# Full-height zero-filled operands, row-wise gain loads, and a reordered first stage in a streaming encoder step

**Trace summary.** The page is one execution under the profiler, slowest core; times in us unless marked ns, Lnnn a source line. Parts: engine busy times, 40 slices in busy tenths (PEclk is TensorE's granted clock), DMA queues, the critical chain, the costliest instruction groups (busy, mean ns, idle before and its releaser), DMA issues.

```text
span 1328.5 us, 18308 instructions
## 1 busy us (share of the span) xinstructions
PE 1258.7 (95%) x6808; PEld 1083.8 (82%) x6808; DVE 1005.9 (76%) x1068; ACT 782.1 (59%) x798; POOL 127.0 (10%) x128
## 2 busy tenths in 40 slices
PE   7999999977989999899999999999999999999996
PEld 5899999966878677788888888887887888888885
DVE  3755556389938532588888888888889889888996
ACT  2533345543533212577777777777777777777773
POOL 4312000234520000110000000000000000000110
PEclk9999999988999989699999999999999999999999
DMA  9799952331340043399999999999999999999981
GB/s 254 239 408 400 358 185 81 125 126 64 128 154 10 33 163 126 148 386 387 387 393 383 356 389 380 357 389 380 365 383 352 391 377 358 386 368 344 398 316 39
DMA packets 179050, 374.20 MB, mean 282 GB/s; under 512 B 9697, under 2 KB 49649, under 8 KB 178990
## 3 DMA queue, kind: packets, MB, share of 16 engines
q1 hardware_dynamic: 165086, 335.89, 69.8%
q0 software_dynamic: 9536, 33.06, 6.4%
q10 hardware_dynamic: 4368, 4.47, 1.0%
HBM read 341.14 MB, written 32.25 MB: 281 GB/s over the span
## 4 chain that ended last, share of the span: by engine, by line
PE 80%; DVE 12%; issue 4%; ACT 3%; DMA 1%; SPq 0%; DVEq 0%; ACTq 0%
PE P L631 76%; DVE rstd L1537 2%; DVE w_lo L1749 2%; ACT w_hi L1305 2%; DVE regE L1544 1%; PE P L1047 1%; DVE xl L1757 1%; DVE regC L1551 1%; PE P L843 1%; DVE ring L1522 1%; DVE QS L1546 1%; PE P L648 1%; DMA regD<-in_state_pool 1%; DVE hTl L1778 0%; PE P L1014 0%
## 5 line engine op out<-in xcount | busy, mean ns | idle before, releaser
L1749 DVE TENSOR_TENSOR w_lo<-ring,w_hi 128x2048 fp32r<-128x2048 f32 x264 | 603.7, 2291 | 88.0 <-ACT w_hi L1305 87.2
L1305 ACT ACTIVATE w_hi<-ring 128x2048 fp32r<-128x2048 f32 x264 | 506.1, 1922 | 186.3 <-PE P L631 180.9
L631 PE MATMUL P<-w_hi,xh 128*128 128x512 f32 (+1 forms) x768 | 291.0, 379 | 4.2 <-DVE xl L1757 2.8
L631 PE MATMUL P<-w_hi,xl 128*128 128x512 f32 (+1 forms) x768 | 286.5, 373 | 0.0
L631 PE MATMUL P<-w_lo,xh 128*128 128x512 f32 (+1 forms) x768 | 286.3, 373 | 0.0
L631 PE MATMUL P<-uh,w_hi 128*128 128x288 f32 x656 | 198.9, 303 | 11.0 <-issue 3.7
L631 PE MATMUL P<-uh,w_lo 128*128 128x288 f32 x656 | 195.1, 297 | 0.0
L631 PE MATMUL P<-ul,w_hi 128*128 128x288 f32 x592 | 176.7, 298 | 0.0
L631 PEld LDWEIGHTS P<-w_hi,xh 128*128 128x128 f32 x768 | 145.5, 189 | 29.0 <-issue 2.9
L631 PEld LDWEIGHTS P<-w_hi,xl 128*128 128x128 f32 x768 | 145.3, 189 | 25.7
L631 PEld LDWEIGHTS P<-w_lo,xh 128*128 128x128 f32 x768 | 145.6, 190 | 23.7
(11 more groups left out here) (304 smaller groups left out, 1369.7 us busy)
## 6 DMA issues: line engine op xcount, KB each, us to landing
ring<-in_w_moe_gu SPq DMA_DIRECT2D x176, 1024.0 KB, 7.2
ring<-in_w_moe_down SPq DMA_DIRECT2D x88, 1024.0 KB, 6.8
ring<-in_w_ffn_gu SPq DMA_DIRECT2D x22, 1024.0 KB, 16.5
x_rows<-QS POOLq DMA_DIRECT2D x23, 512.0 KB, 12.0
ring<-in_w_ffn_down SPq DMA_DIRECT2D x4, 2816.0 KB, 11.2
y_rows<-QS POOLq DMA_DIRECT2D x19, 512.0 KB, 21.2
ring<-in_w_kvf SPq DMA_DIRECT2D x4, 2048.0 KB, 8.1
ring<-in_w_q SPq DMA_DIRECT2D x2, 2048.0 KB, 8.9
```

What stands on the lines that cost most here:

```text
L631: return pe.matmul(out, lhsT, rhs, start=start, stop=stop, **kw)
L1305: act.activation(w_hi[:, n % AHEAD, :], piece(n), ACT.Copy).then_inc(S("a_hi"), 1)
L1749: dve.tensor_tensor(w_lo[:, n % AHEAD, :], piece(n), w_hi[:, n % AHEAD, :].bitcast(F32), ALU.subtract)\
```

**Timings so far.**

| | before |
|---|---|
| median of 3 runs | 1330.69 us (1329.77 to 1331.15) |
| profiled execution, its own time | 1330.21 us |
| span of the profile | 1328.5 us |
| mean granted TensorE clock | 0.975 |
| PE busy | 1258.7 us, 95% |
| DVE busy | 1005.9 us, 76% |
| ACT busy | 782.1 us, 59% |
| POOL busy | 127.0 us, 10% |
| chain that ended last | PE 80%, DVE 12%, issue 4%, ACT 3%, DMA 1% |
| line L631 (the helper that issues all products) in that chain | 76% |

**Task.**

```python
def pool_mixer(u, hist, start_pos, w_pool, pool_scale):
    full_f = jnp.concatenate([hist, u], axis=1)
    csum = ...                                   # running sum of full_f
    for g, w in enumerate((2, 4, 8, 16)):
        lo, hi = g * 256, (g + 1) * 256
        win_sum = end[:, :, lo:hi] - csum[:, s0:s0 + n, lo:hi]
        groups.append(win_sum / cnt)
    diff = pooled - u
    y = jnp.einsum('bngc,gce->bnge', diff, w_pool)
    return y * pool_scale, full[:, -15:]

u = rms_norm(h, g_pool_norm); h = h + pool_mixer(u, ...)
u = rms_norm(h, g_ffn_norm[0]); h = h + swiglu(u, w_ffn_gu, w_ffn_down)      # 1024 -> 2816 -> 1024
k, v, logf = shared_kv(h); h = h + fox_attend(q, k, v, ...) @ w_o
logits = rms_norm(h, g_ffn_norm[1]) @ w_router; top_v, top_i = lax.top_k(logits, 2)
h = h + sum_e gates[e] * swiglu(u, w_moe_gu[e], w_moe_down[e])
```

**Patch.** The pieces of rows above 32 (in the input's third tile) are set to zero, and the products that had 32, 47 or 64 rows take 128. The six gain vectors are loaded as rows of 128 elements into a 48-row block and turned by one transpose on TensorE. The transposes of the 256 prompt rows are all placed ahead of those of the sample rows. In the first stage band products of chunks 0 to 3 come first, then pooling products of two chunks and band products of two chunks in turn. The first weight block of the SwiGLU is split in two halves. The routing mask is multiplied by a mask of valid rows. DVE's chains of dependent operations use one semaphore instead of several.

```diff
@@ loads
+            sp.wait_ge(S("xtok_zero"), 1)
             sp.dma_start(xtok[NS:NS + HIST, 2, :], ins["state_pool"][0, 0]).then_inc(S("x_in2"), 16)
...
-            for dst, src in ((g_pool, ins["g_pool_norm"][0]), (p_scale, ins["pool_scale"][0]),
-                             (g_ffn[:, 0], ins["g_ffn_norm"][0])):
-                    act.dma_start(dst[:, :], src.rearrange("(c p) -> p c", p=128)).then_inc(S("first_gains"), 16)
-            for rows in (slice(0, NS), slice(96, 128)):
-                act.dma_start(g_row[rows, :], ins["g_pool_norm"][0:1].to_broadcast([NS, D])).then_inc(S("g_row"), 16)
+            for i, src in enumerate((ins["g_pool_norm"][0], ins["pool_scale"][0], ins["g_kv_norm"], ins["g_attn_norm"][0],
+                                     ins["g_ffn_norm"][0], ins["g_ffn_norm"][1])):
+                act.dma_start(gain_rows[KC * i:KC * i + KC, :], src.rearrange("(c p) -> c p", p=128)).then_inc(S("gain_rows"), 16)
...
@@ TensorE, input rows
-            for t in range(3):
-                pe.wait_ge(S(f"x_in{t}"), 32 if t == 2 else 16)
+            pe.wait_ge(S("gain_rows"), 96)
+            pe.transpose(P[7][:, 0:6 * KC], gain_rows[0:6 * KC, :], ident[0:6 * KC, 0:6 * KC]).then_inc(S("gains_mm"), 1)
+            for t in range(2):
+                pe.wait_ge(S(f"x_in{t}"), 16)
             for c in range(KC):
-                for t in range(3):
-                    r = 128 if t < 2 else NS
-                    m = pe.transpose(P[c][:, 128 * t:128 * t + r], xtok[0:r, t, 128 * c:128 * c + 128], ident[0:r, 0:r])
-                m.then_inc(S("xT_mm"), 1)
+                if c == KC - 1:
+                    pe.wait_ge(S("gains"), 1)
+                for t in range(2):
+                    m = pe.transpose(P[c][:, 128 * t:128 * t + 128], xtok[:, t, 128 * c:128 * c + 128], ident[:, :])
+            pe.wait_ge(S("x_in2"), 32)
+            for c in range(KC):
+                pe.transpose(P[c][:, 256:384], xtok[:, 2, 128 * c:128 * c + 128], ident[:, :]).then_inc(S("xT_mm"), 1)
...
@@ TensorE, band and pooling products
-                mm(bank[:, NP:NP + NS + HIST], x[0:NS + HIST, 2, :], from2[0:NS + HIST, g, 0:NS + HIST], False, True,
+                mm(bank[:, NP:NP + NS + HIST], x[:, 2, :], from2[:, g, 0:NS + HIST], False, True,
                    skip_group_check=True).then_inc(S("band_mm"), 1)
...
+            for c in range(4):
+                band_products(c)
+            arrived(pe, U_POOL)
+            pe.wait_ge(S("xT"), KC)
+            for g in range(4):
+                pool_products(2 * g)
+                pool_products(2 * g + 1)
+                if g < 2:
+                    band_products(2 * g + 4)
+                    band_products(2 * g + 5)
...
@@ TensorE, first block of the SwiGLU
-                pe.wait_ge(S("ffn_wl"), f + 1)
+                if f:
+                    pe.wait_ge(S("ffn_wl"), f)
...
                 for half in range(2):
+                    if f == 0:
+                        pe.wait_ge(S("first_lo"), half + 1)
...
@@ TensorE, routing and x_turn
-            mm(P[7][:, 2 * NE:3 * NE], before[0:NS, :], masks[0:NS, 2 * NE:3 * NE], False, False, skip_group_check=True)
+            mm(P[7][:, 2 * NE:3 * NE], before[:, :], masks[:, 2 * NE:3 * NE], False, False, skip_group_check=True)
...
-                        r = 128 if t < 2 else NS
-                        m = mm(P[4 + half][:, CAP * j:CAP * j + CAP], htok[0:r, t, 128 * c:128 * c + 128],
-                               pick0[0:r, t, :], t == 0, t == 2)
+                        m = mm(P[4 + half][:, CAP * j:CAP * j + CAP], htok[:, t, 128 * c:128 * c + 128],
+                               pick0[:, t, :], t == 0, t == 2)
...
@@ ScalarE
             for c in range(KC):
-                if c == 4:
-                    ffn_high(0)
+                if c in (1, 2):
+                    band_out(2 * c + 2)
+                    band_out(2 * c + 3)
+                if c == 3:
+                    arrived(act, U_GU)
+                if c in (3, 5):
+                    cols = slice(1024 * (c // 5), 1024 * (c // 5) + 1024)
+                    act.activation(w_hi[:, 0, cols].rearrange("p (k n) -> p k n", k=KC), first_raw(cols), ACT.Copy).then_inc(S("first_hi"), 1)
                 act.wait_ge(S("pooled"), c + 1)
                 act.activation(uh[:, c, :], hT[:, c, :], ACT.Copy, scale=g_ffn[:, 0, c:c + 1]).then_inc(S("u_high"), 1)
...
@@ VectorE
+            for rows in (slice(32, 64), slice(64, 128)):
+                m = dve.memset(xtok[rows, 2, :], 0.0)
+            m.then_inc(S("xtok_zero"), 1)
...
+            dve.wait_ge(S("gains_mm"), 1)
+            dve.tensor_copy(gains[:, :], P[7][:, 0:6 * KC]).then_inc(S("gains"), 1)
...
             for c in range(KC + 1):
+                if c in (2, 4):
+                    old_rows(c + 2)
+                    old_rows(c + 3)
...
-                if c == 5:
-                    ffn_low(0)
+                if c in (4, 6):
+                    first_low(c // 6)
...
+            then(dve.tensor_tensor(key[:, :, :], m1[:, :, :], m2[:, :, :], ALU.add))
+            dve.tensor_tensor(key[:, :, :], key[:, :, :], bc(valid[:, :]), ALU.mult).then_inc(S("routed"), 1)
```

More of the change, by code:

```diff
@@ L124, in build_program @@
         sels = sb("sels", [128, H, NS])
-        g_pool = sb("g_pool", [128, KC]); p_scale = sb("p_scale", [128, KC]); g_kv = sb("g_kv", [128, KC])
-        g_attn = sb("g_attn", [128, KC]); g_ffn = sb("g_ffn", [128, 2, KC])
+        gains = sb("gains", [128, 6 * KC])
+        g_pool, p_scale, g_kv, g_attn = (gains[:, KC * i:KC * i + KC] for i in range(4))
+        g_ffn = gains[:, 4 * KC:6 * KC].rearrange("p (l c) -> p l c", l=2)
         gk = sb("gk", [128, 1]); gq = sb("gq", [128, 1]); gq8 = sb("gq8", [128, 1]); bf = sb("bf", [H, 1])
@@ L265, in ffn_raw, with first_raw @@
             return w[:, :, 128 * (f % 2):128 * (f % 2) + 128]
+        def first_raw(cols):
+            h = KC * (cols.start // 1024)
+            return ffn_raw(0)[:, h:h + KC, :]
         def ffn_part(part, f):
@@ L501, in _ @@
             assert made == CONSTS
-            for dst, src in ((g_kv, ins["g_kv_norm"]), (g_attn, ins["g_attn_norm"][0]), (g_ffn[:, 1], ins["g_ffn_norm"][1])):
-                with nc.allow_non_contiguous_dma(reason="a gain for each feature, 4 KB"):
-                    pool.dma_start(dst[:, :], src.rearrange("(c p) -> p c", p=128)).then_inc(S("gains_in"), 16)
+            for rows in (slice(0, NS), slice(96, 128)):
+                pool.dma_start(g_row[rows, :], ins["g_pool_norm"][0:1].to_broadcast([NS, D])).then_inc(S("g_row"), 16)
             for half in range(2):
@@ L659, in _, with band_products @@
             pe.wait_ge(S("bands"), 4)
-            for c in range(KC):
+            wp = slot(U_POOL)[:, 0:2048].rearrange("p (g k n) -> p (g k) n", g=4, k=2)
+            def band_products(c):
                 g, bank = c // 2, P[c % 4]
@@ L668, in _, with pool_products @@
                 mm(bank[:, 128:256], x[:, 1, :], from1[:, g, :], False, False, skip_group_check=True)
-                mm(bank[:, NP:NP + NS + HIST], x[0:NS + HIST, 2, :], from2[0:NS + HIST, g, 0:NS + HIST], False, True,
+                mm(bank[:, NP:NP + NS + HIST], x[:, 2, :], from2[:, g, 0:NS + HIST], False, True,
                    skip_group_check=True).then_inc(S("band_mm"), 1)
[L672 to L675, removed]
+            def pool_products(c):
                 g = c // 2
@@ L703, in _ @@
                 sweep, chunks = dn_chunks(i)
-                pe.wait_ge(S("ffn_wl"), FC + i + 1)
+                pe.wait_ge(S("ffn_wl"), FC + i)
                 if i == 6:
@@ L1122, in _, with band_out @@
             act.activation(from1[:, :, :], band[:, :, 0:128], ACT.Copy, scale=rs_tok[:, 1:2]).then_inc(S("bands"), 1)
-            act.wait_ge(S("first_gains"), 48)
-            for c in range(KC):
+            act.wait_ge(S("gains"), 1)
+            def band_out(c):
                 act.wait_ge(S("band_mm"), c + 1)
                 act.activation(diff[:, c, :], P[c % 4][:, 0:TOK], ACT.Copy, scale=g_pool[:, c:c + 1]).then_inc(S("diff_a"), 1)
+            for c in range(4):
+                band_out(c)
             def ffn_high(f):
@@ L1391, in _, with then @@
         def _(dve):
[L1392 to L1398, removed]
+            steps = 0
+            def then(ins):
+                nonlocal steps
+                steps += 1
+                ins.then_inc(S("dve_step"), 1)
+                dve.wait_ge(S("dve_step"), steps)
             dve.memset(rs_tok[:, :], 1.0).then_inc(S("x_rstd"), 1)
+            for rows in (slice(32, 64), slice(64, 128)):
+                m = dve.memset(xtok[rows, 2, :], 0.0)
+            m.then_inc(S("xtok_zero"), 1)
             dve.memset(band2[:, :, :], 0.0)
             dve.wait_ge(S("const"), EARLY)
-            then(dve.reciprocal(inv_cnt[:, :], counts[:, :]), "dve_setup")
+            then(dve.reciprocal(inv_cnt[:, :], counts[:, :]))
             old = slice(NS, NS + HIST)
```

(79 more changed lines are left out.)

59 lines of the change are left out of this document (22 added, 37 removed).

**Effect.** Faster: a run takes 1.2% less time than it did.

| | before | after |
|---|---|---|
| median | 1330.23 us (1329.36 to 1331.15, 4 runs) | 1314.64 us (1310.60 to 1318.06, 4 runs) |
| ratio of the times | | 0.9882, 95% interval 0.9849 to 0.9914 |
| profiled execution, its own time | 1330.21 us | 1310.60 us |
| span of the profile | 1328.5 us | 1308.7 us |
| mean granted TensorE clock | 0.975 | 0.981 |

Its executions spread over 7.5 us, those of the kernel before over 1.8 us.

What follows compares the result with a forecast made beforehand. The prediction took TensorE to bound the kernel. First stage 1.7 + 2.0 + 2.3 - 1.0 = 5.0 us plus first expert 4.1 us: 1330.7 - 9.1 = 1321.6 us, 8 times in 10 between 1316.5 and 1326.5 us.

Steps and rivals of the forecast that it cites:

- what is saved ahead of the experts reaches the end: Whole kernel: savings ahead of the SwiGLU, or between routing and first expert, arrive at the end in full.
- The bands were to start 1.7 us earlier: First stage: full-height transposes save 2.6 us, DVE work gives some back, so band products start 1.7 us earlier.
- That interleaving: First stage: pooling products between band products save TensorE nothing by itself, but let DVE and ACT finish earlier.
- The step that failed: band products: First stage: band products lose their 0.23 us gap a chunk and a little load time, 2.0 us in all.
- The gap of 0.33 us in the transposes: First-stage transposes: a 0.33 us gap per chunk where operand height changes; full height makes 24 transposes 2.6 us shorter.
- The same step again: selection products: First expert: full height cuts each chunk from 1.88 to 1.4 us, 3.8 us over 8 chunks.
- The wait of 2.28 us for the low half of the first weights: Ahead of the first SwiGLU product: this wait goes, because the split is halved and begins earlier; 2.3 us saved.
- waits for the last chunks of `ul`: First stage, ahead of the SwiGLU: about 1.0 us comes back as these waits.

Runs made afterwards that it cites:

- run 22: Not a run number but the words "had run 22 added products": the kernel before with 22 products added ahead of the transposes; 1327.88 us, ratio 0.9988.

**Why the prediction was wrong: direction right, size short by 6.5 us.**

**Main cause.** Products whose operands had 32 or 47 rows, mixed among products of 128 rows, cost TensorE twice: time at each change of height, and a granted clock of 0.50 (1.2 GHz) through most of the stretches in which they run. With only the heights changed in the kernel before, and order, loads and weight split left alone, the kernel took 1309.7 us against 1330.6 us, a ratio of 0.9846 (0.9829 to 0.9862); its band products took 5.7 us instead of 14.4, its selection products 8.1 instead of 15.1. With everything but the heights it took 1327.9 us. The Trainium skill, page "TensorE: Matmul & The Clock Gate", section "Part 1: The HAM clock gate", says that the array runs at one of two clocks and that its recent activity sets which. The trace agrees with that much: only 1.00 and 0.50 were recorded, and the clock followed what TensorE had been doing.

The times at which the same work begins, in the profiled executions (us):

| | before | after | heights alone | all but heights | order undone |
|---|---|---|---|---|---|
| first band product | 16.01 | 14.43 | 14.54 | 15.50 | 15.50 |
| first SwiGLU product | 41.59 | 28.10 | 30.36 | 36.02 | 31.77 |
| first selection product | 532.60 | 519.25 | 519.45 | 528.90 | 521.88 |
| first expert's product | 551.32 | 530.43 | 530.63 | 547.65 | 533.12 |
| end of the span | 1328.5 | 1308.7 | 1308.5 | 1325.1 | 1311.5 |

**Where it was right.** As forecast, TensorE bounds the kernel, and what is saved ahead of the experts reaches the end: of 20.9 us saved at the first expert's product, 19.8 us are left at the end of the span. The 1.1 us lost in between were not followed up. The bands were to start 1.7 us earlier; they started 1.58 us earlier. That interleaving saves TensorE nothing held as well: with the order undone the kernel took 1313.4 us against 1314.6 us.

**The step that failed: band products.** The prediction had them lose the gap of 0.23 us a chunk that stands at the short weight loads, and a little load time, 2.0 us in all. They lost 14.42 - (2.96 + 1.47 + 1.47) = 8.5 us. Two things were wrong. The price of a change of height was taken to be its visible gap, and the pace of the mixed passes was kept for full-height ones: 12.4 us were left for 48 passes, 0.26 us each, where they take 0.20 us at clock 0.50 and 0.12 us at 1.00. And the clock was put at nothing. A chunk costs, in us:

| | clock 0.50 | clock 1.00 |
|---|---|---|
| mixed heights | 1.80 | 0.99 |
| full height | 1.20 | 0.74 |

At the clock that the kernel before had, the heights are worth 8 x (1.80 - 1.20) = 4.8 us, where the prediction had 2.0, and the clock then 8 x (1.20 - 0.74) = 3.7 us. Taken the other way round the clock is worth 8 x (1.80 - 0.99) = 6.5 us and the heights 2.0 us. That this equals the prediction's 2.0 is chance, since its gap was read at 0.50.

**Why the clock was missed.** The profile shows a clock of 1.00 for the band products of the kernel before. What contradicts it is the length of single weight loads: 0.334 us there, 0.333 us in the selection products at a recorded 0.50, 0.190 us in the pooling products right behind. Full-height loads last 0.335 us at a recorded 0.50 as well, so it isn't the mixed heights that make them long. The gap of 0.33 us in the transposes says the same: when TensorE had run 22 added products ahead of them, it was 0.17 us at full clock and 0.33 us from the moment at which the clock fell.

**The same step again: selection products.** They were to lose 3.8 us, by full-height loads at 0.23 us each, and lost 15.06 - 8.05 = 7.0 us. Here the 0.50 was in the record, and the forecast took it as given. With full heights the first 20 passes took 4.05 us at 0.50, 0.20 us each. At that pace 48 take 9.7 us, so 5.3 us go to the heights, 0.33 us for each of 16 changes, where the trace shows gaps of 0.22 us. The other 1.7 us are the clock, which rose in the midst of them, and in the kernel before did not. In all five profiles with full heights in the selection products they took 8.05 to 8.11 us, in all three with 32 rows 15.06 us.

In the two traces both terms together are 9.7 us better than forecast. They stand 19.8 us apart, the medians 15.6 us, because the profiled execution of the new kernel is its fastest; what its slower executions lose, and where, no trace shows.

**That mixed products hold the clock down, not a cold start.** With 22 products added from 1.67 us on in the kernel before, the clock was up when the mixed transposes began, after 0.58 us of idle time, fell within them at 11.8 us without any idle time above 0.33 us, and was 0.50 for all 14.42 us of band products; the kernel took 1327.9 us. It isn't that transposes count for nothing: with only the heights changed, full-height transposes alone brought the clock up, as their weight loads tell, 0.230 us at first and 0.141 us from 12.7 us on. Mixed products can also run at full clock, as they did with pooling products between them (0.99 us a chunk), so it is no fixed property of them. By what measure the mixed stream is too little for the clock, the runs don't show.

**Waits at the SwiGLU.** The wait of 2.28 us for the low half of the first weights went, and waits for the last chunks of `ul` came back (1.03 us in one place), as forecast. But in the kernel before the clock also fell to 0.50 for 3.4 us in the first SwiGLU block, and after it did not. From the first SwiGLU product to the first selection product the two traces need 491.01 and 491.15 us, so all of this evens out.

**The rest of the change.** Order, row loads and split weights together are worth 1330.6 - 1327.9 = 2.6 us with short heights, and no gain can be measured from them beside full ones: heights alone took 1309.7 us (1309.2 to 1312.6), the full change 1314.6 us (1310.6 to 1318.1). That the rest costs something there is likely, but the intervals of the two ratios overlap. In the kernels that have the rest of the change TensorE idles for 1.6 to 3.1 us before the bands, against 0.8 us with the heights alone. When it idled 2.6 us, in the kernel with the order undone, the clock was 0.50 from 15.1 to 22.0 us, and the same 48 band passes took 8.82 us instead of 5.72. This fits the spread of 7.5 us in the change; with that idle time filled by 8 added products the spread was 1.9 us, and the median 1314.1 us. That it is the cause of the spread is likely, and not shown.

**What to carry to other kernels.**

Pad short operands with zeros to the height of their neighbours when they stand between full-height products: a change of height costs 0.10 to 0.13 us at full clock and 0.30 to 0.33 us at half, more than the gap that the trace shows, and the stream of mixed products can keep TensorE at half its clock though it is never idle. Before a stretch's pace is taken as the price of an operation, look at how long single weight loads last: in these f32 products 0.19 us is full clock and 0.33 us half, in the transposes 0.14 and 0.23 us (with operands of mixed height 0.18 us), also ahead of the first recorded change, where the clock column cannot be relied on. If the mixed heights must stay, group them: grouped, a pair of band chunks took 1.67 us, mixed 1.98 us. And try the single part of a change by itself: here the heights alone did at least as well as the whole.

**What the runs showed of the hardware that was not expected.**

- The clock fell from 1.00 to 0.50 at 11.8 us in a stream of transposes of 128 and 32 rows in which TensorE counted as busy for all of 9 to 12 us, and stayed there for 20.5 us: 17 us of mixed products and the first 3.4 us of full-height ones.
- The cost of a change of height grows with the slower clock: the gap in the transposes is 0.17 us at 1.00 and 0.33 us at 0.50. For band products the change costs 0.30 us at 0.50 (a mixed chunk 1.80 us, a full-height one 1.20 us, two changes) and 0.10 to 0.13 us at 1.00.
- 48 passes of the same shape took 5.72 us after 0.83 us of idle time and 8.82 us after 2.59 us, in which the clock fell.
- Full-height transposes alone brought the clock up: their weight loads last 0.230 us until 11.9 us and 0.141 us from 12.7 us on.
